# Norm roots on four columns, squares added on VectorE, reordered MLP tiles and a tail in rounded passes, in a three-layer sequence model

## Chip, cores and metric

The kernel runs on one core of one Trainium2 chip. The metric is the device time of one launch in microseconds (us), as the median of several runs. Engines in the profile: PE is TensorE (PEld its weight loads), DVE VectorE, ACT ScalarE, POOL GpSimd, SP SyncE, which issues most DMAs.

## The reference

x has 512 rows of 1024 features. Two blocks follow one another, then a third.

```python
for layer in range(2):
    u = rms_norm(h, g[0])
    u = attention_mixer(u, ...) if layer == 0 else rwkv7_mixer(u, ...)
    h = h + rms_norm(u, g[1])
    u = rms_norm(h, g[2])
    u = square(relu(u @ mlp_w1[layer])) @ mlp_w2[layer]    # 1024 -> 4096 -> 1024
    h = h + rms_norm(u, g[3])
# third block
proj = rms_norm(x, g_pre) @ w_in
y_s = glu(gelu(s5(s5_x)) @ w_glu) * silu(s5_g);   z_s = y_s @ w_bs
y_l = rg_lru(conv(lru_x)) * silu(lru_g);          z_l = y_l @ w_bl
merged = sigmoid(gate_s) * z_s + sigmoid(gate_l) * z_l
x = x + rms_norm(merged @ w_out, g_post)
x = x + (p @ w_ple) * sigmoid(x @ w_ple_gate)
```

`rms_norm(x, g)` is x * rsqrt(mean(x * x) + eps) * g with the mean over the 1024 features of a row. There are ten of them, numbered 0 to 9 here: 0 and 1 around attention, 2 and 3 around MLP 0, 4 and 5 around the RWKV mixer, 6 and 7 around MLP 1, 8 and 9 around the third block's mixers.

## The kernel before, in words

Everything is kept transposed: features on the 128 partitions, the 512 rows of x as columns. h, u and the like are eight tiles of 128x512 (`tile(buf, i)`). The code is written per engine, with semaphores; the order on each engine is the order of its code.

**Products.** `dense` (L538) computes one output tile after another in PSUM banks 0 and 1 in turn: for output tile j it runs over k input tiles x. All weights come through one stream of blocks of eight 128x128 units (512 KB) into a ring of four slots. SyncE loads block b once the output tile that last used slot b - 4 is done. For names in `SPLIT` a product is three passes on rounded fp32r operands (L561 to L563): weight high x input high, weight low x input high, weight high x input low. There ScalarE copies a block into `ring_hi` (`split_high`, L1053) and GpSimd subtracts it from the ring in place (`split_low`, L2047), two blocks ahead of use (`AHEAD`). Other names, r, k, rv, o, glu, w_bs, w_bl, w_out, ple and gate among them, are plain fp32 (L564), which the trace records as two matmuls per product. `lead` runs the first two output tiles (`LEAD`) together, input tile by input tile, so that each input tile can be used as soon as it exists.

**Norms.** ScalarE squares the eight tiles (`squares`, L1047), TensorE multiplies each by a 128x128 matrix of 1/1024 into bank 7, so that the mean stands on every partition for all 512 columns (`mean_square`, L599). ScalarE takes the root of 128x512 (`root_mean`, L1069), VectorE the reciprocal of 128x512 into bank 6 (`inverse_root`, L1516), and VectorE's `scaled` multiplies by it. For odd norms VectorE first adds the squares of tiles 1 to 6 to tile 0's (`sum_squares`), and TensorE takes two means (`summed_squares`, L607, and tile 7's). Even norms 0, 4 and 8 take eight. Norms 2 and 6 (`FOLDED`) are not applied before the up projection but after its relu and square: bank 6 then holds 1 / (mean + eps).

**MLP.** Up in two halves (a, b) of 16 output tiles, each followed by its half of down. In half a the lead interleaves the eight means of the folded norm with the two first output tiles (L617, L722). VectorE: `evacuate(j)` (L1722) multiplies relu(y) by y out of PSUM and frees the bank; `middle(j)` (L1728) scales by bank 6, waits for ScalarE's rounded copy `mid_high(j)`, and subtracts it. Its order in half a is: evacuate 0 and 1, add eps, reciprocal, then for j from 0 to 15 evacuate(j) from j = 2 on and middle(j) (L1736). ScalarE's order (L1218) is:

```python
for j in range(LEAD):
    positive(j)
for j in range(FT // 2):
    if j:
        split_high(b0 + j + AHEAD)
    if j >= LEAD:
        positive(j)
    mid_high(j)
```

**Tail.** After the recurrent parts come glu (8 output tiles, 4 products each), w_bs (8 x 4), w_bl (8 x 10), w_out (8 x 8), ple (8 x 2) and gate (8 x 8). In glu, tile 2x is the gate: ScalarE takes its sigmoid (`glu_gate`, L1467) between pieces of the decay work (`decay_rates`), VectorE multiplies it with tile 2x+1 out of PSUM, frees both banks with this one operation (L2011), and multiplies s5g by the product (L2013). During w_bs VectorE runs the LRU recurrence (L2019 to L2024), whose output w_bl reads. GpSimd merges gs and gl (L2139). w_out's output goes to `wbuf` (`take_out`, L1088), norm 9 is applied (`post_norm`, L1549), which gives h; gate reads h, and its output goes through sigmoid (L1494), a product (L2037), a sum (L2142) and a DMA.

## Time and profile before

| | us |
|---|---|
| median of 3 runs (2524.84 to 2527.57) | 2525.5 |
| the profiled execution, as timed | 2526.6 |
| its span in the profile | 2524.8 |
| TensorE busy | 2369.8 (94%) |
| VectorE busy | 1206.6 (48%) |
| ScalarE busy | 897.7 (36%) |
| GpSimd busy | 737.9 (29%) |

The mean granted clock of TensorE over the span is 0.981 of full speed. The span is one execution from first to last instruction; busy shares count instructions, and a matmul's end is modelled, so single matmuls overlap in the rows: what counts is the distance from start to start. A line number can be a helper's, so that all plain products stand at L564, and every weight split at L1058 and L2051. In the timeline, the bracket says how long the engine had been idle and what released it.

### The profile page before, as it was taken

Reading aid. Unit: us, or ns where it says so; the run is one execution under the profiler, and the core shown is the slowest. Engines: PE = TensorE matmul, PEld = TensorE weight load, DVE = VectorE, ACT = ScalarE, POOL = GpSimd, SP = SyncE. Lnnn points to the kernel's source line nnn. Section 1 sums busy time; section 2 is a strip of 40 time slices with the busy share of each in tenths; the row PEclk is TensorE's granted clock in tenths of the full one; section 3 lists DMA queues with packets and bytes.
Section 4 is the critical chain, followed back from the end, with each engine's and each line's share of the span. In section 5 each row is a group of like instructions: output and inputs, shape, how many; then the busy total and the mean of one; then the engine's idle time right before and its main releaser. Section 6 shows DMA issues by size and latency. Waiting matters only on the chain.

```text
span 2524.8 us, 49895 instructions
## 1 busy us (share of the span) xinstructions
PE 2369.8 (94%) x21416; PEld 1671.9 (66%) x21416; DVE 1206.6 (48%) x1987; ACT 897.7 (36%) x1598; POOL 737.9 (29%) x431
## 2 busy tenths in 40 slices
PE   7999899999889999988999998999997999999998
PEld 4876678888634467777777844888885766753443
DVE  6038342031243665556555525396314899726021
ACT  4248433233222434444444323355323222352021
POOL 3310334344200044343443202444432433330101
PEclk9999999999999999999999998999998999999999
DMA  4321222232212200000000011244222333222222
GB/s 146 105 63 60 67 84 84 100 97 86 90 50 75 68 16 10 10 10 10 4 9 10 18 64 49 99 161 156 92 99 73 112 109 117 85 82 75 75 75 75
DMA packets 49897, 181.00 MB, mean 72 GB/s; under 512 B 5600, under 2 KB 5856, under 8 KB 49440
## 3 DMA queue, kind: packets, MB, share of 16 engines
q1 hardware_dynamic: 46064, 166.95, 19.6%
q10 hardware_dynamic: 3632, 11.08, 1.1%
q8 instruction: 162, 2.65, 0.5%
q14 instruction: 39, 0.32, 0.0%
HBM read 167.45 MB, written 10.55 MB: 71 GB/s over the span
## 4 chain that ended last, share of the span: by engine, by line
PE 81%; issue 8%; DVE 5%; ACT 4%; POOL 1%; DMA 0%; POOLq 0%; ACTq 0%; DVEq 0%
PE ps L564 15%; PE ps L561 14%; PE ps L562 14%; PE ps L563 14%; PE ps L828 5%; PE ps L791 3%; PE ps L808 1%; PE ps L745 1%; PE ps L604 1%; PE ps L1007 1%; PE ps L819 1%; PE ps L657 1%; PE ps L945 1%; POOL ring_lo L2051 1%; PE ps L672 1%
## 5 line engine op out<-in xcount | busy, mean ns | idle before, releaser
L2051 POOL TENSOR_TENSOR ring_lo<-ring,ring_hi 128x1024 fp32r<-128x1024 f32 x198 | 481.6, 2440 | 881.8 <-ACT ring_hi L1058 881.7
L564 PE MATMUL ps<-arena,ring 128*128 128x512 f32 x1024 | 448.9, 597 | 20.6 <-DVE arena L1776 11.7
L563 PE MATMUL ps<-u_lo,ring_hi 128*128 128x512 f32 x968 | 385.6, 398 | 0.0
L564 PEld LDWEIGHTS ps<-arena,ring 128*128 128x128 f32 x1024 | 194.3, 191 | 272.8 <-issue 238.5
L1058 ACT ACTIVATE ring_hi<-ring 128x1024 fp32r<-128x1024 f32 x198 | 207.1, 1051 | 77.1 <-DMA ring<-in_wall 73.4
L561 PE MATMUL ps<-mlp_u_hi,ring_hi 128*128 128x512 f32 x512 | 211.8, 414 | 8.8 <-POOL ring_lo L2051 7.4
L563 PEld LDWEIGHTS ps<-u_lo,ring_hi 128*128 128x128 f32 x968 | 184.0, 190 | 43.6
L562 PE MATMUL ps<-mlp_u_hi,ring_lo 128*128 128x512 f32 x512 | 203.8, 398 | 0.0
L561 PE MATMUL ps<-mid_hi,ring_hi 128*128 128x512 f32 x512 | 203.4, 397 | 0.0
L563 PE MATMUL ps<-mid_lo,ring_hi 128*128 128x512 f32 x512 | 202.5, 396 | 0.0
L562 PE MATMUL ps<-mid_hi,ring_lo 128*128 128x512 f32 x512 | 202.5, 395 | 0.0
L1726 DVE TENSOR_TENSOR arena<-ps,arena 128x512 f32<-128x512 f32 (+1 forms) x64 | 44.2, 691 | 257.6 <-ACT arena L1209 257.6
L828 PE MATMUL ps<-ring 64*64 64x32 f32 x4608 | 150.9, 219 | 12.5 <-ACT ring L1355 9.1
L828 PEld LDWEIGHTS ps<-ring 64*64 64x64 f32 x4608 | 144.3, 135 | 25.3 <-issue 19.2
L2097 POOL TENSOR_TENSOR ring<-ring,consts 128x512 f32<-128x512 f32 x80 | 115.8, 1468 | 150.4 <-PE ps L791 124.8
L561 PE MATMUL ps<-in_u_hi,ring_hi 128*128 128x512 f32 x352 | 142.0, 403 | 6.9 <-DVE u_lo L1534 6.9
L562 PE MATMUL ps<-in_u_hi,ring_lo 128*128 128x512 f32 x352 | 139.9, 398 | 0.0
L561 PEld LDWEIGHTS ps<-mlp_u_hi,ring_hi 128*128 128x128 f32 x512 | 97.6, 191 | 37.9 <-issue 12.1
L562 PEld LDWEIGHTS ps<-mlp_u_hi,ring_lo 128*128 128x128 f32 x512 | 97.6, 191 | 27.1 <-issue 4.7
L561 PEld LDWEIGHTS ps<-mid_hi,ring_hi 128*128 128x128 f32 x512 | 96.2, 188 | 23.9 <-issue 0.5
L562 PEld LDWEIGHTS ps<-mid_hi,ring_lo 128*128 128x128 f32 x512 | 96.2, 188 | 23.5 <-issue 0.5
L563 PEld LDWEIGHTS ps<-mid_lo,ring_hi 128*128 128x128 f32 x512 | 96.2, 188 | 23.4
(395 smaller groups left out, 3893.3 us busy)
## 6 DMA issues: line engine op xcount, KB each, us to landing
ring<-in_wall SPq DMA_DIRECT2D x273, 512.0 KB, 3.4
s_tables<-arena ACTq DMA_DIRECT2D x16, 512.0 KB, 3.0
arena<-s_tables SPq DMA_DIRECT2D x16, 512.0 KB, 3.9
arena<-bias_lines SPq DMA_DIRECT2D x16, 448.0 KB, 4.3
arena<-in_lora SPq DMA_DIRECT2D x8, 384.0 KB, 3.1
h<-in_x SPq DMA_DIRECT2D x1, 2048.0 KB, 8.0
out<-arena ACTq DMA_DIRECT2D x8, 256.0 KB, 2.8
consts<-in_consts SPq DMA_DIRECT2D x1, 1280.0 KB, 14.2
```

The lines of the kernel that those rows point to most:

```text
L561: nc.tensor.matmul(y, w_hi, high, start=x == 0, stop=False)
L562: nc.tensor.matmul(y, w_lo, high, start=False, stop=False)
L563: return nc.tensor.matmul(y, w_hi, low, start=False, stop=x == k - 1)
L564: return nc.tensor.matmul(y, ring[:, at:at + P], rhs(x), start=x == 0, stop=x == k - 1)
L604: nc.tensor.matmul(bank(7), const("mean"), square_tile(n, x), start=x == 0, stop=x == DT - 1).then_inc(sem("sq_used"), 1)
L657: tr = nc.tensor.transpose(bank(4 + n % 2)[:, x * P:(x + 1) * P], p_sb[n % 4][:, SINK_AT + x * P:SINK_AT + (x + 1) * P], const("ident"))
L791: mm = nc.tensor.matmul(out[rows, at], a[rows, at], b[rows, at], start=True, stop=True)
L828: mm = nc.tensor.matmul(columns_of_level(out[rows, at], l, h), a[rows, at], columns_of_level(b[rows, at], l, h), start=True, stop=True)
L1058: nc.scalar.activation(ring_hi[:, slot], ring[:, slot], ACT.Copy).then_inc(sem("weights_high"), 1)
L1726: TT(mid[:, at], bank((t0 + j) % 2), relu[j % 2], ALU.mult).then_inc(y_taken, 1)
L2051: G.tensor_tensor(ring_lo[:, slot], ring[:, slot], ring_hi[:, slot].bitcast(F32), ALU.subtract).then_inc(sem("weights_split"), 1)
L2097: G.tensor_tensor(chunks(R[d]["LM"]), chunks(R[d]["L"]), mask("level", d * LEVELS + l), ALU.mult).then_inc(sem("level_masked"), 1)
```

## The change

1. Roots. The mean is taken with the squares as weights and one column of 1/1024 as the moving operand, four products of 128x1 per tile (`mean_columns`), so that bank 7 holds the mean of the 512 rows of x as 128 partitions x 4 columns. Root and reciprocal work on these four columns. `spread_root` brings them back: four products of the broadcast column (as weights, 128x128) with the unit matrix fill bank 6. The constant `mean` shrinks to four columns, and `ident` moves next to it.
2. Folded norms 2 and 6. Their squares go to `wbuf`, VectorE adds all eight (`sum_squares(first_norm)` ahead of its first evacuate), and TensorE takes one mean, halfway through output tile 2, and spreads the root halfway through tile 3.
3. MLP half a. ScalarE splits block 3 right after its first two relus; `middle` and `mid_high` run two tiles behind `evacuate`.
4. Glu. VectorE multiplies s5g by the sigmoid first, then by the second tile out of PSUM; ScalarE's sigmoid frees its bank itself.
5. Tail. w_out, ple and gate join `SPLIT`: their 18 weight blocks are split, and the merged tiles, p and h are split into high and low parts. w_out's output goes to a buffer `late`, since `wbuf` holds the high parts. The root of norm 9 is spread after ple's first tile.

```diff
-SPLIT = {"qk", "v", "attn_out", "w_in", ..., "down1b"}
+SPLIT = {"qk", "v", "attn_out", "w_in", ..., "down1b",
+         "w_out", "ple", "gate"}
...
+def summed(n):
+    return DT - 1 if n in FOLDED else DT - 2 if n % 2 else 0
...
             def mean_square(n, x):
                 pe.wait_ge(sem("sq_ready"), DT * n + x + 1)
                 if x == 0 and n:
                     pe.wait_ge(sem("rms_ready"), n)
-                nc.tensor.matmul(bank(7), const("mean"), square_tile(n, x),
-                                 start=x == 0, stop=x == DT - 1).then_inc(sem("sq_used"), 1)
+                mean_columns(square_tile(n, x), x == 0, x == DT - 1)
+
+            def mean_columns(squares, first, last):
+                for b in range(BLOCKS):
+                    mm = nc.tensor.matmul(bank(7)[:, b:b + 1], squares[:, b * P:(b + 1) * P], const("mean", 0, 1),
+                                          start=first and b == 0, stop=last and b == BLOCKS - 1)
+                mm.then_inc(sem("sq_used"), 1)
+
+            def spread_root(n):
+                pe.wait_ge(sem("root_inverted"), n + 1)
+                for b in range(BLOCKS):
+                    mm = nc.tensor.matmul(bank(6)[:, b * P:(b + 1) * P], root_inverse[:, b:b + 1].to_broadcast([P, P]),
+                                          const("ident"), start=True, stop=True)
+                mm.then_inc(sem("rstd_ready"), 1)
...
+            def folded_root(n):
+                def between(j):
+                    if j == LEAD:
+                        pe.wait_ge(sem("sq_summed"), sums_before(n + 1))
+                        pe.wait_ge(sem("rms_ready"), n)
+                        mean_columns(square_tile(n, 0), True, True)
+                    if j == LEAD + 1:
+                        spread_root(n)
+                return between
...
-                up("a", lead=split_tile(n + 1, first_norm))
+                up("a", lead=split_tile(n + 1), midway=folded_root(first_norm))
...
-            dense("w_out", lambda x: tile(gs, x),
-                  rhs_ready=lambda j, x: pe.wait_ge(sem("merged"), x + 1) if j == 0 else None, midway=summed_squares(9))
+            dense("w_out", lambda x: (tile(in_u_hi, x), tile(gs_lo, x)),
+                  rhs_ready=lambda j, x: pe.wait_ge(sem("merged_split"), x + 1) if j == 0 else None, midway=summed_squares(9))
             mean_square(9, DT - 1)
-            pe.wait_ge(sem("p_loaded"), 16)
-            dense("ple", lambda x: pT[:, x * SEQ:(x + 1) * SEQ])
-            dense("gate", lambda x: tile(h, x),
-                  rhs_ready=lambda j, x: pe.wait_ge(sem("h_ready"), 4 * DT + x + 1) if j == 0 else None)
+            pe.wait_ge(sem("p_split"), 1)
+            dense("ple", lambda x: (tile(pT_hi, x), tile(pT_lo, x)), after=lambda j: spread_root(9) if j == 0 else None)
...
+            dense("gate", lambda x: (tile(in_u_hi, x), tile(gs_lo, x)), lead=h_parts)
...
             def root_mean(n):
                 act.wait_ge(sem("sq_used"), means_before(n + 1))
-                nc.scalar.activation(rstd[:, :], bank(7), ACT.Sqrt, bias=const("eps", 0, 1)).then_inc(sem("rms_ready"), 1)
+                nc.scalar.activation(root, bank(7)[:, 0:BLOCKS], ACT.Sqrt, bias=const("eps", 0, 1)).then_inc(sem("rms_ready"), 1)
...
                         for j in range(LEAD):
                             positive(j)
-                        for j in range(FT // 2):
-                            if j:
+                        split_high(b0 + 1 + AHEAD)
+                        for j in range(LEAD, FT // 2 + LEAD):
+                            if j < FT // 2:
                                 split_high(b0 + j + AHEAD)
-                            if j >= LEAD:
                                 positive(j)
-                            mid_high(j)
+                            mid_high(j - LEAD)
...
             def glu_gate(x):
-                if x >= 2:
-                    act.wait_ge(sem("s5_gated"), x - 1)
-                nc.scalar.activation(sgt[x % 2], bank(at % 2), ACT.Sigmoid).then_inc(sem("glu_sigmoid"), 1)
+                if x >= 1:
+                    act.wait_ge(y_taken, at)
+                nc.scalar.activation(sgt[x % 2], bank(at % 2), ACT.Sigmoid).then_inc(y_taken, 1)
...
+            take_out("w_out", 9, late, splits=2)
+            b0 = FIRST_BLOCK["gate"]
             for x in range(DT):
                 take_tile("ple", x, tile(gl, x))
+                if x in (1, 3):
+                    split_high(b0 + x // 2)
+            for x in range(DT):
+                act.wait_ge(sem("h_ready"), 4 * DT + x + 1)
+                nc.scalar.activation(tile(in_u_hi, x), tile(h, x), ACT.Copy).then_inc(sem("h_high"), 1)
+                if x == 3:
+                    split_high(b0 + 2)
+            split_high(b0 + 3)
...
             def inverse_root(n):
                 dve.wait_ge(sem("rms_ready"), n + 1)
-                V_.reciprocal(bank(6), rstd[:, :]).then_inc(sem("rstd_ready"), 1)
-                dve.wait_ge(sem("rstd_ready"), n + 1)
+                V_.reciprocal(root_inverse, root).then_inc(sem("root_inverted"), 1)
...
                     if half == 0:
+                        sum_squares(first_norm)
                         for j in range(LEAD):
                             evacuate(part, j)
                         dve.wait_ge(sem("sq_used"), means_before(first_norm + 1))
-                        TS(rstd[:, :], bank(7), NORM_EPS, None, ALU.add).then_inc(sem("rms_ready"), 1)
+                        TS(root, bank(7)[:, 0:BLOCKS], NORM_EPS, None, ALU.add).then_inc(sem("rms_ready"), 1)
                         inverse_root(first_norm)
-                        for j in range(FT // 2):
-                            if j >= LEAD:
+                        for j in range(LEAD, FT // 2 + LEAD):
+                            if j < FT // 2:
                                 evacuate(part, j)
-                            middle(part, j)
+                            if j == LEAD:
+                                dve.wait_ge(sem("rstd_ready"), first_norm + 1)
+                            middle(part, j - LEAD)
...
             for x in range(XT):
+                dve.wait_ge(y_taken, t0 + 2 * x + 1)
+                TT(tile(s5g, x), tile(s5g, x), sgt[x % 2], ALU.mult).then_inc(sem("glu_scaled"), 1)
+                dve.wait_ge(sem("glu_scaled"), x + 1)
                 dve.wait_ge(y_ready, t0 + 2 * x + 2)
-                TT(sgt[x % 2], bank((t0 + 2 * x + 1) % 2), sgt[x % 2], ALU.mult).then_inc(y_taken, 2)
-                TT(tile(s5g, x), tile(s5g, x), sgt[x % 2], ALU.mult).then_inc(sem("s5_gated"), 1)
+                TT(tile(s5g, x), tile(s5g, x), bank((t0 + 2 * x + 1) % 2), ALU.mult).then_inc(y_taken, 1)
...
+            split_low(b0)
+            split_low(b0 + 1)
+            for x in range(DT - 2):
+                pool.wait_ge(sem("h_high"), x + 1)
+                G.tensor_tensor(tile(gs_lo, x), tile(h, x), tile(in_u_hi, x).bitcast(F32), ALU.subtract
+                                ).then_inc(sem("h_split_pool"), 1)
+            for x in range(2, DT):
+                split_low(b0 + x)
             for x in range(DT):
                 pool.wait_ge(sem("gated"), x + 1)
                 G.tensor_tensor(tile(gl, x), tile(gl, x), tile(h, x), ALU.add).then_inc(sem("final"), 1)
```

Left out of the diff: the merged tiles' and p's split (ScalarE copies, VectorE and GpSimd subtract, during w_bl), the last two h tiles' subtraction on VectorE, the placing of the other gate splits (blocks 4 to 7 behind the gate's own sigmoids), and the waits' new counts.

## Rows read from the trace of the kernel before

**Rows 1.** The page: busy shares, and the chain by engine.
```profile
PE 2369.8 (94%) x21416; PEld 1671.9 (66%) x21416; DVE 1206.6 (48%) x1987; ACT 897.7 (36%) x1598; POOL 737.9 (29%) x431
...
PE 81%; issue 8%; DVE 5%; ACT 4%; POOL 1%; DMA 0%; POOLq 0%; ACTq 0%; DVEq 0%
```

**Rows 2.** Windows view: busy us (count) by engine, PEclk, DMA share, GB/s.
```profile
400.00:500.00 100.00, 100.00 (x430) 80.57 (x429) 4.96 (x8) 26.58 (x31) 42.83 (x18) 1.00 0.25 88
688.00:692.00 4.00, 4.00 (x5) 1.68 (x6) 4.00 (x7) 1.45 (x3) 0.00 (x0) 0.50 0.00 0
1568.00:1573.00 5.00, 4.76 (x11) 3.80 (x12) 2.70 (x4) 1.71 (x3) 4.23 (x3) 0.50 0.00 0
```

**Rows 3.** Timeline, tail: start, us, engine, line, operation, [idle before <- releaser].
```profile
2391.23 0.69 DVE L2031 TENSOR_TENSOR arena<-arena,ps 128x512 f32<-128x512 f32 x1 [7.91 <-PE ps L564]
...
2391.93 6.65 SPq L456 DMA_DIRECT2D ring<-in_wall  x2
2392.00 1.26 POOL L2139 TENSOR_TENSOR arena<-arena 128x512 f32<-128x512 f32 x1 [7.34 <-DVE arena L2031]
...
2448.84 0.69 ACT L1073 ACTIVATE rstd<-ps,consts 128x512 f32<-128x512 f32 x1 [0.73 <-PE ps L604]
...
2462.39 55.09 PE L564 MATMUL ps<-h,ring 128*128 128x512 f32 x128
```

**Rows 4.** Lines and page: cost of one operation (ns), and of a load (us).
```profile
L2051 POOL TENSOR_TENSOR ring_lo<-ring,ring_hi 128x1024 fp32r<-128x1024 f32 x198 | 481.6, 2440 | 881.8 <-ACT ring_hi L1058 881.7
...
L1058 ACT ACTIVATE ring_hi<-ring 128x1024 fp32r<-128x1024 f32 x198 | 207.1, 1051 | 77.1 <-DMA ring<-in_wall 73.4
...
ring<-in_wall SPq DMA_DIRECT2D x273, 512.0 KB, 3.4
...
L1686 DVE RECIPROCAL small<-small 128x1 f32<-128x1 f32 x64 | 10.1, 158 | 52.3 <-ACT arena L1156 51.9
...
L1067 ACT ACTIVATE small<-consts 128x1 f32<-128x1 f32 x1 | 0.2, 205 | 0.0
```

**Rows 5.** Timeline, norm 1: mean, root, reciprocal, first scaled tile.
```profile
296.77 1.13 PE L604 MATMUL ps<-u,consts 128*128 128x512 f32 x2 [0.69 <-ACT u L1051]
...
298.65 3.36 DVE L1519 RECIPROCAL ps<-rstd 128x512 f32<-128x512 f32 x1 [7.67 <-ACT rstd L1073]
...
302.05 1.41 DVE L1523 SCALAR_TENSOR_TENSOR arena<-arena,cols,ps 128x512 f32<-128x512 f32 x2
```

**Rows 6.** Timeline, attention: small fp32 matmuls back to back.
```profile
168.45 1.09 PE L657 MATMUL ps<-consts,arena 128*128 128x128 f32 x8
169.47 1.09 PE L672 MATMUL ps<-arena 128*64 128x128 f32 x16
```

**Rows 7.** Timeline, the squares and means of norm 4.
```profile
687.93 10.01 PE L604 MATMUL ps<-sq,consts 128*128 128x512 f32 x16 [6.88 <-ACT sq L1051]
...
694.09 1.28 DVE L1557 TENSOR_TENSOR h<-h,arena 128x512 f32<-128x512 f32 x2
```

**Rows 8.** Timeline, the first tiles of MLP 0.
```profile
307.16 0.74 DVE L1561 SCALAR_TENSOR_TENSOR u_lo<-h,cols,mlp_u_hi 128x512 fp32r<-128x512 f32 x1
...
309.08 0.74 DVE L1561 SCALAR_TENSOR_TENSOR u_lo<-h,cols,mlp_u_hi 128x512 fp32r<-128x512 f32 x1
...
326.92 0.50 PE L561 MATMUL ps<-mlp_u_hi,ring_hi 128*128 128x512 f32 x1 [0.71 <-DVE arena L1726]
...
336.46 0.48 PE L561 MATMUL ps<-mlp_u_hi,ring_hi 128*128 128x512 f32 x1 [3.70 <-POOL ring_lo L2051]
```

**Rows 9.** Timeline, glu: the gates on ACT, and what TensorE waits for.
```profile
2265.61 8.83 PE L564 MATMUL ps<-arena,ring 128*128 128x512 f32 x16 [3.53 <-DVE arena L2011]
...
2279.01 0.60 ACT L1472 ACTIVATE arena<-ps 128x512 f32<-128x512 f32 x1
...
2291.23 9.29 PE L564 MATMUL ps<-arena,ring 128*128 128x512 f32 x21 [0.84 <-DVE arena L2011]
...
2329.88 6.28 PE L564 MATMUL ps<-arena,ring 128*128 128x512 f32 x14 [2.12 <-DVE arena L2024]
```

97 lines of the change are left out of this document (74 added, 23 removed).

## The prediction

> **What bounds the kernel now.** I read the page first, for the busy shares and the chain. TensorE is busy for 94% of the span and holds 81% of the chain that ended last; no other engine is above 48% [rows 1]. So time can come from two places: fewer or cheaper TensorE passes, and stretches in which TensorE waits for another engine. The windows view prices the passes. In a dense stretch of the MLP, where each product is three rounded passes, 430 passes fill 100 us at full clock: 0.2326 us a pass, 0.698 us a product. The gate projection has 64 products in plain fp32, each recorded as two matmuls, 128 in 55.09 us: 0.86 us a product [rows 2, 3]. Then the timeline around each place the diff touches, for what ends TensorE's waits there: the norms' roots, the first MLP tiles, the glu gates [rows 5, 7, 8, 9].
>
> **Cheaper passes in the tail.** w_out, ple and gate (64, 16 and 64 products) go from 0.86 to 0.698 us: 144 x 0.1625 = 23.4 us, all on TensorE's path, which runs there almost without a gap [rows 3]. What it costs:
>
> Each of the 18 weight blocks now needs a copy on ScalarE (1.05 us) and a subtraction on GpSimd (2.44 us) [rows 4]. A w_out tile takes 8 x 0.698 = 5.6 us, more than either, and both engines are nearly idle there (GpSimd has 1.26 us per tile) [rows 3]. A slot is refilled three tiles (16.7 us) before its next use; two loads issued together take up to 6.65 us to issue and about 3.4 us to land [rows 3, 4], so 6.7 + 3.4 + 1.05 + 2.44 = 13.6 us fits. Cost zero; without this cover it is a rival below. The merged tiles' split lies behind the other tiles of w_bl: tile 7 is merged at 2393.3 [rows 3], its two parts are there 1.4 us later, and the first output tile wants them at 2391.2 + 7 x 0.698 = 2396.1. Nothing. The p split and its wait lie in w_bl too.
>
> w_out with its mean now takes 57.6 us (2391.2 to 2448.84 [rows 3]): 55.0 of products, 2.6 of means and hand-over. I keep 2.8 beside 64 x 0.698 = 44.7: 47.5, a gain of 10.1 us.
>
> From there, ple and gate now take 13.75 + 55.1 = 68.7 us [rows 3]. After: ple 11.2, the spread of root 9 inside it 1.1 (priced below), gate 44.7. And one new wait: h's high parts stand on ScalarE behind all eight ple evictions. The last ends some 0.9 us after TensorE's last ple product, then copy 0.63 and GpSimd's subtraction 1.27, so the gate's first product waits 2.9 us. From then on tile parts come every 1.27 us against 2 x 0.698 = 1.40 us of products, so nothing more is late; GpSimd's splits of gate blocks 2 and 3 end just as tiles 2 and 3 want them. The final additions queue behind split 7, but 1.27 against 5.6 us per tile is caught up before tile 7. 59.9 us, a gain of 8.8. Tail: 18.9 us.
>
> **Roots.** Now, from the mean's last matmul to the first scaled tile: square root over 512 columns 0.69, reciprocal 3.36, hand-overs: 297.90 to 302.05, 4.15 us [rows 3, 5]. After: square root on four columns 0.20 (the 128x1 row), reciprocal 0.16 (128x1) [rows 4], spread of four 128x128 fp32 products, that is eight records: eight of that shape take 1.09 us [rows 6]; with 0.15 of hand-overs 1.6 us. It saves 2.55 us per exposed root.
>
> The mean's own price changes: two records of 512 columns (1.13 with the drain [rows 5]) become eight that load 128x128 weights and stream one column. No row shows that shape. Upper end: the same loads with 128 columns, 1.09 us [rows 6]. Lower end: sixteen loads of 64 columns take 1.09 us too [rows 6], so half, 0.55. I take 1.0, the nearest row's, and the means cost nothing and save nothing. At half clock the upper end would be 2.2 us; this matters for norms 0, 4 and 8, whose eight means follow a TensorE pause of 6.9 us and begin at half clock (0.50 [rows 2]).
>
> Speaking for the cheap end, in a sentence of its own: the Trainium skill (TensorE: Matmul & The Clock Gate, LDWEIGHTS) puts a weight load at columns / 1.2 ns without regard to the array's clock, 107 ns, an estimate of 0.86 us for eight, by which the ten sets that lie behind dense work would give 1.4 us more; no row here has loads as the bound at half clock.
>
> Norms 3 and 4: root 3 comes 2.55 us earlier. Then squares and means: before, the first three means run slow and all end at 697.9, while VectorE's last h is ready at 695.4 (one per 1.26 us) [rows 7]. With means at 1.0 to 1.3 us VectorE's pace holds and the last mean comes 1.7 us after h instead of 2.6: 0.9 gained. Root 4 saves 2.55, less 0.7 for a spread that may still run slow. Sum 5.3 us; norms 7 and 8 repeat the shape, 5.3 us. Norm 0 keeps its table load and its means; its 2.55 is taken as 2.5. Together 13.1. Norm 9's root is in the tail, norms 1 and 5 come next.
>
> **MLP's first tiles.** The lead (two output tiles at once) goes from 305.4 to 326.0; once the clock is full it is TensorE's own pace: six passes (1.40) and two mean records (0.86), 2.25 us per input tile [rows 2, 3]. Now the means leave: 1.40 us, and VectorE's three operations, 1.92 us per tile (307.16 to 309.08 [rows 8]), bind. Root 1 at 299.5; the last split ends about 16 us after it, 315.5; TensorE's lead ends at 317.0 (it begins at half clock as before, and VectorE's pace hides what that costs). Then a new wait: VectorE first adds seven squares, each 0.69 like the two-operand work of [rows 3] and 0.03 of hand-over, 5.1 us, and only then evicts tile 0, so tile 2 starts at 321.4 instead of 326.9; a wait of 4.4 us where 0.71 stood. The 3.70 us wait before tile 3 goes: it came from a weight split that ScalarE held behind the first middle product and so behind the 3.36 us reciprocal [rows 8]; the split now stands ahead, and is done by 322. The mean (1.0) and the spread (1.1) lie inside tiles 2 and 3. Tile 4 starts at 321.4 + 11.2 + 2.1 = 334.7 instead of 336.46 + 5.6 = 342.0: 7.4 us for norm 1 and MLP 0. At the end of the half, two middle products more are left to do (4.2 us); the third down block is then split at 10.7 us after the last up tile and wanted at 11.2: hidden, by little.
>
> MLP 1 shows the same two waits (two of each in the trace; one stands in [rows 8]), but there the 3.7 us wait was followed by 5 us at half clock (0.50 [rows 2]); without it 2.4 us more, 9.8. Whether the new 4.4 us wait drops the clock is open: of the two waits of 3.7 us one did, one did not. I charge half of 2.4 to each MLP. 6.2 + 8.6 = 14.8 us.
>
> **Glu.** Tile 2x+2 now waits until VectorE has taken both tiles of pair x (0.84 us a time, 3.53 at the first) [rows 9]. After, ScalarE's sigmoid frees the bank. But ScalarE, with its table loads, gives its third gate at 2279.6 whatever TensorE does (2279.01 + 0.60 [rows 9], behind decay work and two table loads), so tile 6 starts at 2279.65, two tiles end at 2286.5, and w_bs starts there instead of 2291.23: 4.6. VectorE's recurrence, for which w_bl waits at 2329.88 [rows 9], starts right behind the last glu product and moves along. I take 4.5 us.
>
> **Sum.** 18.9 + 13.1 + 14.8 + 4.5 = 51.3 us against the profiled execution's 2526.6 (span 2524.8 and 1.8 around it): 2475.3. The runs' median is 2525.5, 1.1 lower, so 2474.2 us.
>
> **Rivals.** A: the small means are dear at half clock, 2.2 us a set. Then norms 4 and 8 are TensorE-bound: eight sets 17.6 us where ten stood, so each pair of norms gives -2 instead of 5.3, and norm 0 about -2 instead of 2.5: 19 us lost, 2493. For: their lead-in is cold in the rows, 0.50. Against: attention's small fp32 products keep 0.136 us a record [rows 6], which half clock would not allow, between waits of their own. Chance 0.12.
>
> The Trainium skill's load rule above (TensorE: Matmul & The Clock Gate, LDWEIGHTS) speaks against A: by it no set would exceed the 0.86 us at either clock.
>
> B: the clock holds at full through the new waits, the h parts are on time, and the means cost 0.55: 2.4 + 2.9 + 3 more, 2466. Chance 0.18.
>
> C, slower: the weight splits set the tail's pace. If a block's load, copy and subtraction came one after another after each tile with no run ahead in the ring, a block would take 6.65 + 1.05 + 2.44 = 10.1 us: 18 x 10.1 = 182 us where 144 x 0.86 = 124 stand, +58 against 32.4 gained elsewhere, 2551. It decides once a block takes over 124 / 18 + 32.4 / 18 = 8.7 us. For: before tile 3 of the MLP just this chain held TensorE for 3.70 us. Against: dense MLP stretches split a block per 5.6 us with no gap [rows 2]. Chance 0.02.
>
> D: little changes, because the new waits (h parts, adds of squares) eat what the passes give: they would have to cost 50 us and I count 12. Chance 0.01.
>
> The forecast itself has 0.67. The likeliest case gives the time. The range takes in B's 2466 and most of the way to A, since a moderate price of the means is likelier than its end: 2463 to 2490. A measurement here tells 0.2%, 5 us, from no change. Faster by more: all but C and D, 0.97; within 0.01; slower 0.02.
>
> **What would show it.** The 128 gate records become 192, about 0.233 us apart, and the tail from the last w_bl tile to the end shrinks by 19 us. DVE reciprocals of 128x512 for norms vanish (ten, 33.6 us). The gap between a mean's end and the first scaled tile is 1.6 us. Before MLP tile 2 TensorE waits some 4.4 us for VectorE, before tile 3 not at all. Before the gate projection it waits about 3 us for GpSimd. I am wrong if the means at norms 4 and 8 come more than 1.3 us apart, if a w_out tile takes over 5.7 us, or if the clock falls in more places than before.

## The result, and the profile after

The changed kernel takes 2504.05 us (median of 4 runs, 2502.5 to 2506.35) where the kernel before took 2525.39 beside it: a ratio of 0.9915, 95% interval 0.9897 to 0.9932. It is faster by 21 us; 51 had been forecast, and the time lies outside the range. The profiled execution took 2503.01 us, with a span of 2501.2. From the timelines of both kernels, each stretch from TensorE's first instruction of one stage to that of the next, in us:

| stretch | before | after | gained | forecast |
|---|---|---|---|---|
| start to first qk product (norm 0) | 28.63 | 30.38 | -1.8 | 2.5 |
| to norm 1's first mean | 263.64 | 264.80 | -1.2 | 0 |
| to norm 3's first mean (norm 1, MLP 0) | 379.61 | 376.98 | 2.6 | 6.2 |
| to r's first product (norms 3, 4) | 37.74 | 37.64 | 0.1 | 5.3 |
| to norm 5's first mean | 813.40 | 810.85 | 2.5 | 0 |
| to norm 7's first mean (norm 5, MLP 1) | 383.37 | 381.31 | 2.1 | 8.6 |
| to w_in's first product (norms 7, 8) | 33.50 | 34.52 | -1.0 | 5.3 |
| to w_out's first product (glu, w_bs, w_bl) | 451.34 | 447.32 | 4.0 | 4.5 |
| to the end (tail) | 133.6 | 117.4 | 16.2 | 18.9 |

The gains add up to 23.5 (the two spans differ by 23.6), the forecasts to 51.3. The tail and glu came nearly as worked out. The norms and the MLPs, 27.9 us of the forecast, gave 2.0.

The page after: TensorE's share of busy time and of the chain hardly moved, which tells nothing of this; the answers stand in the windows and the timeline. The mean granted clock over the span fell from 0.981 to 0.976.
```profile
span 2501.2 us, 50825 instructions
...
PE 2366.9 (95%) x21828; PEld 1747.2 (70%) x21828; DVE 1198.8 (48%) x2011; ACT 921.9 (37%) x1633; POOL 796.2 (32%) x456
...
PE 79%; issue 9%; DVE 5%; ACT 4%; POOL 2%; DMA 0%; POOLq 0%; ACTq 0%; DVEq 0%
```

The norms, in TensorE's timeline after. These answer to [rows 5, 7]: L626 is the small mean, eight records to a set (one input tile); L634 the spread, which brings the root back to 128x512.
```profile
9.16 13.79 PE L626 MATMUL ps<-consts,sq 128*128 128x1 f32 x64 [9.16 <-ACT sq L1102]
24.85 2.07 PE L634 MATMUL ps<-consts,small 128*128 128x128 f32 x8 [1.91 <-DVE small L1597]
299.71 1.05 PE L626 MATMUL ps<-consts,u 128*128 128x1 f32 x8 [0.69 <-ACT u L1102]
301.33 2.08 PE L634 MATMUL ps<-consts,small 128*128 128x128 f32 x8 [0.57 <-DVE small L1597]
680.25 1.05 PE L626 MATMUL ps<-consts,u 128*128 128x1 f32 x8 [1.44 <-ACT u L1102]
685.78 13.81 PE L626 MATMUL ps<-consts,sq 128*128 128x1 f32 x64 [2.76 <-ACT sq L1102]
```
Eight sets of norm 4 take 13.81 us, 1.73 a set, where eight old means took 10.0 [rows 7]; a single set behind dense work takes 1.05. The spread takes 2.08 us at norms 0 and 1.

Windows after (busy us and count by engine, then PEclk, DMA share, GB/s): norm 1's spread, norm 4's sets, tile 2 of MLP 0 in two parts, tile 2 of MLP 1, down a of MLP 1 behind its new wait, the gate's start.
```profile
301.00:303.40 2.40, 2.07 (x8) 1.78 (x8) 0.18 (x1) 1.00 (x2) 1.32 (x1) 0.56 0.33 131
685.78:699.59 13.81, 13.81 (x64) 13.73 (x64) 7.45 (x12) 4.41 (x7) 0.00 (x0) 0.50 0.00 1
327.00:332.00 5.00, 4.87 (x12) 3.80 (x13) 0.67 (x2) 0.00 (x0) 1.69 (x1) 0.50 0.00 0
332.00:337.00 5.00, 5.00 (x27) 4.24 (x26) 0.58 (x3) 0.60 (x1) 0.00 (x0) 1.00 0.00 0
1552.00:1557.50 5.50, 4.72 (x11) 3.74 (x12) 1.32 (x3) 0.00 (x0) 2.33 (x1) 0.51 0.00 0
1660.00:1665.00 5.00, 5.00 (x15) 4.03 (x16) 4.86 (x6) 1.11 (x2) 2.44 (x1) 0.68 0.66 249
2446.80:2452.00 5.20, 5.17 (x15) 3.79 (x16) 5.00 (x4) 5.15 (x7) 5.20 (x4) 0.67 0.01 4
```
TensorE runs at 1.2 GHz (0.50, half clock) through all of norm 4's sets, busy for the whole window and waiting for nothing. Norm 0's sets take as long (13.79 us), but there the trace's clock reads 1.00; it records no fall before 161.3 us. That norm 0 ran at half clock is read from the pace of its records alone (0.213 us from start to start, as at norm 4).

The timeline around MLP 0's first tiles, VectorE, GpSimd and TensorE, and the one new wait of MLP 1. They answer to [rows 8]:
```profile
319.05 7.43 DVE L1620 TENSOR_TENSOR arena<-arena 128x512 f32<-128x512 f32 x7
```
```profile
323.16 5.53 POOL L2143 TENSOR_TENSOR ring_lo<-ring,ring_hi 128x1024 fp32r<-128x1024 f32 x2 [18.74 <-ACT ring_hi L1109]
```
```profile
327.13 0.79 PE L578 MATMUL ps<-mlp_u_hi,ring_hi 128*128 128x512 f32 x1 [5.63 <-DVE arena L1805]
...
1659.98 0.80 PE L578 MATMUL ps<-mid_hi,ring_hi 128*128 128x512 f32 x1 [2.57 <-POOL ring_lo L2143]
```
The seven additions take 7.43 us, TensorE waits 5.63 us for them and the eviction behind them, and then works 5 us at half clock. The 3.70 us wait before tile 3 is gone.

The tail. TensorE's wait before the gate, and VectorE's additions to h beside GpSimd's weight split:
```profile
2446.83 0.50 PE L578 MATMUL ps<-in_u_hi,ring_hi 128*128 128x512 f32 x1 [2.84 <-POOL gs_lo L2244]
```
```profile
2436.81 0.69 DVE L1636 TENSOR_TENSOR h<-h,arena 128x512 f32<-128x512 f32 x1
2437.41 0.74 DVE L1600 SCALAR_TENSOR_TENSOR arena<-arena,cols,ps 128x512 f32<-128x512 f32 x1
2438.07 2.25 DVE L1636 TENSOR_TENSOR h<-h,arena 128x512 f32<-128x512 f32 x1
```
```profile
2437.25 2.52 POOL L2143 TENSOR_TENSOR ring_lo<-ring,ring_hi 128x1024 fp32r<-128x1024 f32 x1 [9.08 <-ACT ring_hi L1109]
```

### The profile page after: what moved, and what is told of

The parts are those of the page before. It is cut to its first block, busy times and chain, and to the rows that moved or that the text cites. A ratio compares the mean times of both kernels' runs of the same rounds, so it can differ in the third digit from the quotient of the medians.

```text
span 2501.2 us, 50825 instructions
## 1 busy us (share of the span) xinstructions
PE 2366.9 (95%) x21828; PEld 1747.2 (70%) x21828; DVE 1198.8 (48%) x2011; ACT 921.9 (37%) x1633; POOL 796.2 (32%) x456
## 4 chain that ended last, share of the span: by engine, by line
PE 79%; issue 9%; DVE 5%; ACT 4%; POOL 2%; DMA 0%; POOLq 0%; ACTq 0%; DVEq 0%
PE ps L578 14%; PE ps L579 14%; PE ps L580 14%; PE ps L581 11%; PE ps L871 5%; PE ps L834 3%; PE ps L626 2%; POOL ring_lo L2143 2%; PE ps L851 1%; PE ps L788 1%; PE ps L1052 1%; PE ps L862 1%; PE ps L697 1%; PE ps L712 1%; PE ps L988 1%
## 5 line engine op out<-in xcount | busy, mean ns | idle before, releaser
L2143 POOL TENSOR_TENSOR ring_lo<-ring,ring_hi 128x1024 fp32r<-128x1024 f32 x216 | 525.3, 2439 | 923.7 <-ACT ring_hi L1109 923.5
L581 PE MATMUL ps<-arena,ring 128*128 128x512 f32 x864 | 381.3, 601 | 13.3 <-DVE arena L1858 7.6
L581 PEld LDWEIGHTS ps<-arena,ring 128*128 128x128 f32 x864 | 164.8, 192 | 226.5 <-issue 201.5
L1109 ACT ACTIVATE ring_hi<-ring 128x1024 fp32r<-128x1024 f32 x216 | 226.1, 1052 | 94.5 <-DMA ring<-in_wall 90.7
L578 PE MATMUL ps<-mlp_u_hi,ring_hi 128*128 128x512 f32 x512 | 206.5, 403 | 20.4 <-DVE arena L1805 11.2
L578 PE MATMUL ps<-in_u_hi,ring_hi 128*128 128x512 f32 x480 | 193.7, 404 | 5.6 <-POOL gs_lo L2244 2.8
L579 PE MATMUL ps<-in_u_hi,ring_lo 128*128 128x512 f32 x480 | 190.5, 397 | 0.0
L871 PEld LDWEIGHTS ps<-ring 64*64 64x64 f32 x4608 | 144.3, 135 | 23.9 <-issue 18.4
L578 PEld LDWEIGHTS ps<-in_u_hi,ring_hi 128*128 128x128 f32 x480 | 90.9, 189 | 41.5 <-issue 13.0
```

What stands on the lines that cost most here:

```text
L578: nc.tensor.matmul(y, w_hi, high, start=x == 0, stop=False)
L579: nc.tensor.matmul(y, w_lo, high, start=False, stop=False)
L581: return nc.tensor.matmul(y, ring[:, at:at + P], rhs(x), start=x == 0, stop=x == k - 1)
L871: mm = nc.tensor.matmul(columns_of_level(out[rows, at], l, h), a[rows, at], columns_of_level(b[rows, at], l, h), start=True, stop=True)
L1109: nc.scalar.activation(ring_hi[:, slot], ring[:, slot], ACT.Copy).then_inc(sem("weights_high"), 1)
L2143: G.tensor_tensor(ring_lo[:, slot], ring[:, slot], ring_hi[:, slot].bitcast(F32), ALU.subtract).then_inc(sem("weights_split"), 1)
```

## The experiments

Diffs are against the changed kernel unless said, cut at `...`. "The pair 3, 4" is the time from norm 3's last mean set (the one with the 1.44 us wait) to r's first product, 29.55 us after and 29.69 before; from norm 3's first set it is 8.09 more (37.64). "The pair 7, 8" is the same from norm 7's last set to w_in's first product, 26.43 after and 25.45 before. Medians are of 4 runs, each set beside fresh runs of the kernel before.

**The same kernel again**, as a yardstick.

> The changed kernel once more, unchanged, as a yardstick for the variants. Theory: where it loses more than the variants explain (attention 264.8 us from the first qk product to norm 1's mean against 262.3 to 262.7 in three variants with the same code there, 1.7 us between w_bl and gate), the clock falls at places that differ from one execution to the next; then this profile shows another clock row there, and the time stays at 2500 to 2506 us. Rival: those losses belong to this program; then the same segments come out within 0.3 us again, and 2504 us.

2501.9 us, ratio 0.9899 (0.9882 to 0.9916). Attention took 262.87 us here, not 264.80: the theory. The 1.7 us between w_bl and gate came again (125.37 us both times; 123.66 in evens_wide): there the rival, as far as two profiles tell. It is one fall of the clock behind w_bl's 2.12 us wait (0.58 from 2322 to 2326 in the first profile of the changed kernel). So the changed kernel's own medians lie 2 us apart, and a variant must move the time by more than that, or a segment must carry the verdict.

**The tail alone.** Against the kernel before: only the rounded passes of w_out, ple and gate.
```diff
-SPLIT = {"qk", "v", "attn_out", "w_in", "up0a", ..., "down1b"}
+SPLIT = {"qk", "v", "attn_out", "w_in", "up0a", ..., "down1b", "w_out", "ple", "gate"}
```
The operands of the three products are split as in the change.

> The kernel before with w_out, ple and gate in rounded passes and nothing else of the change (all ten norms with their 512-column means, roots and reciprocals). Theory: the tail gives what its passes give less one wait for h's parts. The prediction had 18.9 us for it, and the two traces show 16.2 us from the start of w_out to the end (133.6 us before, 117.4 after), so 16 to 19 us under the kernel before: 2507 to 2509 us. Rival: the tail gave less by itself, and part of its 16 us came from norm 9's cheap root and from the glu gates; then 12 us or less, 2513 us or more. By the theory the rest of the change together gives only 3 to 5 us of the 32 predicted.

2507.1 us, ratio 0.9933 (0.9916 to 0.9949): 18.4 us under the 2525.5 beside it, and 116.2 us from w_out's first product (2388.35) to the end (2504.5) against 133.6. The theory: nearly the whole gain of the change is the tail's, and the rest, forecast at 32 us, gives about 3 to 5 (2507.1 against the changed kernel's 2504.05 and 2501.9).

**Norms 0, 4, 8 full width again.**
```diff
+WIDE = (0, 4, 8)
...
-                mean_columns(square_tile(n, x), x == 0, x == DT - 1)
+                if n in WIDE:
+                    nc.tensor.matmul(bank(7), const("mean"), square_tile(n, x),
+                                     start=x == 0, stop=x == DT - 1).then_inc(sem("sq_used"), 1)
+                else:
+                    mean_columns(square_tile(n, x), x == 0, x == DT - 1)
...
```
Root and reciprocal of these three norms are full width again too.

> The changed kernel, with norms 0, 4 and 8 (the three whose eight means follow a pause of TensorE) on 512-column means, roots and reciprocals again. Theory: at half clock a small mean set takes 1.73 us and the spread 2.08, and that eats the 2.55 us of the short root and more. Norm 0's first product comes 1.75 us earlier again; from norm 3's mean to r's first product (29.55 us in the changed kernel) falls by 2 to 3 us, and the same at norms 7 and 8: 6 to 7 us in all, 2497 to 2498. Rival: VectorE's h and ScalarE's squares set the pace there and the means only fill the gaps; then the long roots cost 2.5 us each, 2509 to 2511.

2491.19 us, ratio 0.9871 (0.9853 to 0.9889). The first qk product comes 1.74 us earlier, the pair 3, 4 takes 1.56 less, the pair 7, 8 2.26 less: 5.6 us, a little under the theory; the rival, 2509 us or more, is out. The whole time fell by 11 to 13 us, 6 more than the theory had. The other 5 to 7 us lie where both programs are the same (0.4 to 2.4 in attention, 1.3 to 3.3 in the recurrent stage, 1.7 in w_bl), and the edit is not shown to give them: adds_pool below, with norms 0, 4 and 8 as in the changed kernel, has the 123.66 us in w_bl too. The segments carry the verdict. In the seven profiles of kernels with small means at norms 4 and 8 and nothing added there, the pair 3, 4 takes 29.55 to 30.81 us and the pair 7, 8 26.25 to 26.43; in the four with full width at both (this one, best_pool, best_wide, best_first) 27.01 to 28.34 and 24.02 to 24.21. TensorE's timeline, norms 3 and 4, and windows over norm 4's means:
```profile
676.24 1.36 PE L633 MATMUL ps<-consts,u 128*128 128x1 f32 x8 [1.44 <-ACT u L1115]
...
683.00 9.55 PE L625 MATMUL ps<-sq,consts 128*128 128x512 f32 x16 [2.76 <-ACT sq L1115]
704.23 2.07 PE L584 MATMUL ps<-arena,ring 128*128 128x512 f32 x2 [11.68 <-DVE arena L1877]
```
```profile
683.00:687.00 4.00, 4.00 (x5) 1.75 (x6) 4.00 (x7) 1.38 (x3) 0.00 (x0) 0.50 0.00 0
687.00:693.00 6.00, 5.55 (x12) 1.54 (x10) 3.44 (x6) 3.44 (x6) 0.00 (x0) 1.00 0.00 0
```
The 512-column means start at half clock as the small ones do, and come back to full clock on the way.

**Is it the clock?** The sets are small in both the fast and the slow places, but the places differ. So work was added, ahead of norms 4 and 8:
```diff
+            def warm():
+
+                for i in range(WARM):
+                    nc.tensor.matmul(bank(5), const("ident"), const("iota", 0, SEQ), start=i == 0, stop=i == WARM - 1)
...
+            warm()
             for x in range(DT):
                 mean_square(4, x)
```
WARM is 4, and norm 8 has the same call.

> The changed kernel, with four dense products of constants into a bank that nobody reads, issued by TensorE in the pause ahead of norm 4's and ahead of norm 8's first mean set (work added, nothing removed). Theory: a small mean set costs 1.73 us because the clock is at half, so with a warm start the eight sets take 1.05 to 1.3 us each as long as the clock holds, 8.5 to 10.5 us for eight in place of 13.81, and the spread 1.05 to 1.2 in place of 2.08; from norm 3's mean to r's first product 34 to 36 us in place of 37.6. Part 2 of it: if one-column products do not hold the clock up, it falls again within the sets, and the last of them and the spread are back at 1.73 and 2.08. Rival: the price lies in the loads or in the wait for squares; then 1.73 us a set all through, and 0 to 1 us is lost for the added products.

2499.43 us, ratio 0.9892 (0.9874 to 0.9910). With work added, the pair 3, 4 takes 26.92 us (2.6 less) and the pair 7, 8 24.73 (1.7 less). TensorE's timeline, and windows over norm 4's sets:
```profile
680.99 5.29 PE L642 MATMUL ps<-consts 128*128 128x512 f32 x8
686.12 8.97 PE L627 MATMUL ps<-consts,sq 128*128 128x1 f32 x64
695.66 2.08 PE L635 MATMUL ps<-consts,small 128*128 128x128 f32 x8 [0.57 <-DVE small L1605]
```
```profile
690.00:691.00 1.00, 1.00 (x11) 1.00 (x10) 1.00 (x3) 0.69 (x2) 0.00 (x0) 1.00 0.00 0
691.00:692.00 1.00, 1.00 (x9) 1.00 (x8) 0.36 (x1) 0.74 (x2) 0.00 (x0) 0.77 0.00 0
692.00:693.00 1.00, 1.00 (x6) 1.00 (x7) 0.00 (x0) 0.36 (x1) 0.00 (x0) 0.50 0.00 0
```
Both parts of the theory. The same sets in the same place fall from 13.81 to 8.97 us when they start at full clock. The first six sets (48 records) run at full clock, 0.112 us from start to start; at 691.5 the clock falls to 0.50, with TensorE busy and nothing waited for, and the last two run at 0.213 us from start to start. The spread behind is back at 2.08. So the price of a set is the clock's. Why the clock falls among the sets is not shown; it was at full, with TensorE busy, for 6.8 us before.

**Work between the sets.** As keep_warm, with a dense product behind each set but the last, at norms 4 and 8:
```diff
                 mean_square(4, x)
+                if x < DT - 1:
+                    nc.tensor.matmul(bank(5)[:, 0:SEQ // 2], const("ident"), const("iota", 0, SEQ // 2), start=True, stop=True)
```

> As keep_warm, and one dense product of 256 columns behind each of the first seven sets of norms 4 and 8. Theory: the clock then holds through all eight sets (granted clock 0.9 or more between 686 and 700 us), a set and its filler take 1.05 + 0.43 = 1.5 us, eight sets 11.5 to 12.5 us, and the spread 1.05 to 1.2 us: 1.5 to 3 us less per pair of norms than the changed kernel, 2497 to 2501 us. Rival: the clock falls in spite of the fillers, a set with filler then takes 2.6 us, eight of them 20 us, and the kernel is 10 us or more slower.

2509.66 us, ratio 0.9938 (0.9919 to 0.9956): the rival, 10 us slower than keep_warm and 6 to 8 than the changed kernel. The clock fell in spite of the fillers, at 689.6; L627 is a set, L782 a filler:
```profile
688.28 0.68 PE L782 MATMUL ps<-consts 128*128 128x256 f32 x2
688.79 1.00 PE L627 MATMUL ps<-consts,sq 128*128 128x1 f32 x8
689.65 1.20 PE L782 MATMUL ps<-consts 128*128 128x256 f32 x2
690.65 1.71 PE L627 MATMUL ps<-consts,sq 128*128 128x1 f32 x8
```
The old 512-column means did better in this spot: they end at full clock and take 9.5 to 10.6 us for eight (six profiles).

**The folded norms, three ways.** First, norms 2 and 6 full width, their means inside the lead as before, the new order of the tiles kept:
```diff
+WIDE = (2, 6)
...
-                up("a", lead=split_tile(n + 1), midway=folded_root(first_norm))
+                up("a", lead=split_tile(n + 1, first_norm), midway=None if first_norm in WIDE else folded_root(first_norm))
```
In this call `split_tile` takes a 512-column mean per input tile.

> The changed kernel, with norms 2 and 6 as before: their means on TensorE inside the lead of the MLP's first product, full-width root by VectorE's power; the new order of evictions, splits and middles stays. Theory: the 5.6 us wait for VectorE before tile 2 and the 5 us at half clock behind it come from the seven additions. Here the lead is some 4.5 us longer (means of 0.86 us per input tile), tile 2 starts near where it does now, with no wait over 1 us and no half clock, and the small mean and spread (2.0 us) are gone: 4 to 5 us per MLP, 2494 to 2496. Rival: the order alone makes the wait, or the full-width reciprocal ahead of the middles opens the 3.7 us wait again; then within 2 us of the changed kernel.

2494.02 us, ratio 0.9878 (0.9861 to 0.9894). Tile 2 starts at 325.74 behind a wait of 0.71 us, and from norm 1's first mean to norm 3's it takes 373.94 us (376.98 and 375.69 in the changed kernel's two profiles), from norm 5's to norm 7's 378.69 (381.31 and 381.49). The theory's mechanism; of its 4 to 5 us per MLP 2 to 3 came. That the median still lies at the theory's 2494 is luck: the rest of the 8 to 10 us under the changed kernel lies in stages that the edit does not touch. Second, GpSimd adds, between its weight splits 3 and 4 of the product:
```diff
+            def add_squares(n):
+                for x in range(1, DT):
+                    pool.wait_ge(sem("sq_ready"), DT * n + x + 1)
+                    if x >= 2:
+                        pool.wait_ge(sem("sq_summed"), sums_before(n) + x - 1)
+                    G.tensor_tensor(square_tile(n, 0), square_tile(n, 0), square_tile(n, x), ALU.add
+                                    ).then_inc(sem("sq_summed"), 1)
```

> The changed kernel, with the seven additions of norms 2 and 6 on GpSimd, one behind each square while the lead runs, in place of VectorE behind the lead. Theory: GpSimd's 1.26 us an addition fits under the lead's 1.9 us per input tile, so that TensorE waits only some 1.5 us before tile 2 and the clock holds: 4.1 us and 2.5 us per MLP, 2491 to 2493. Rival: GpSimd's additions hold VectorE's own two-operand work beside them (2.2 to 2.8 us in place of 0.7 where the trace of after shows the two together), the lead's VectorE pace of 1.9 us per tile goes to 3 us or more, and the gain is given back in the lead: 2500 or more.

2495.11 us, ratio 0.9887 (0.9870 to 0.9903). Tile 2's wait is down to 0.71 us and the clock holds, MLP 0's stretch takes 374.27 us, 1.4 to 2.7 less, and MLP 1's 379.21, 2.1 to 2.3 less: about a third of the theory's 6.6 per MLP. The rest is the rival's: TensorE waits 0.7 to 1.3 us for VectorE at input tiles of the lead. Here too part of the 7 to 9 us of the median lies elsewhere. VectorE's timeline in the lead: L1603, with one SBUF and one PSUM tensor, keeps its time, the lines with two SBUF tensors are held beside GpSimd's addition.
```profile
311.40 1.77 DVE L1643 SCALAR_TENSOR_TENSOR u_lo<-h,cols,mlp_u_hi 128x512 fp32r<-128x512 f32 x1
313.09 0.73 DVE L1603 SCALAR_TENSOR_TENSOR arena<-arena,cols,ps 128x512 f32<-128x512 f32 x1
313.75 1.11 DVE L1639 TENSOR_TENSOR h<-h,arena 128x512 f32<-128x512 f32 x1
```
```profile
310.91 1.71 POOL L2155 TENSOR_TENSOR arena<-arena 128x512 f32<-128x512 f32 x1 [1.91 <-ACT arena L1105]
312.83 1.48 POOL L2155 TENSOR_TENSOR arena<-arena 128x512 f32<-128x512 f32 x1 [0.21 <-ACT arena L1105]
```
Third, the additions stay on VectorE, but GpSimd's split beside them is held back:
```diff
+HELD = 3
...
+            def split_after_sums(first, end, n):
+                for b in range(first, first + RING):
+                    if b == first + HELD:
+                        pool.wait_ge(sem("sq_summed"), sums_before(n + 1))
+                    split_low(b)
+                split_stream(first + RING, end)
```

> The changed kernel, with GpSimd's weight split of the MLP's fourth block waiting until the seven additions are done. Theory: the last addition (2.65 us of the 7.43 for seven in MLP 0, the other six 0.8 each) is held by GpSimd's two splits beside it (5.53 us at 323.16). Held back, seven additions take 5.0 to 5.6 us, TensorE's wait before tile 2 falls from 5.6 to 3.5 to 3.9 us, 3 to 4 us for both MLPs: 2500 to 2502 us. Rival: the additions wait for each other, not for GpSimd; then 7.4 us for seven again, and the split, now later, opens a wait before tile 3: 2504 or more.

2499.89 us, ratio 0.9885 (0.9868 to 0.9901). Seven additions take 5.46 us, TensorE waits 3.70 in MLP 0, as the theory had it, and 4.03 in MLP 1:
```profile
317.36 5.46 DVE L1621 TENSOR_TENSOR arena<-arena 128x512 f32<-128x512 f32 x7
```
```profile
323.47 0.80 PE L579 MATMUL ps<-mlp_u_hi,ring_hi 128*128 128x512 f32 x1 [3.70 <-DVE arena L1806]
```
So 1.9 of the 5.63 us wait was GpSimd's hold on VectorE's last addition, and the rest the additions themselves. The clock fell behind the shorter wait too (0.50 from 323.47 to 328.5).

**The middles catch up.**
```diff
+MIDDLES = {2: (0,), 3: (1,), 4: (2, 3), 5: (4, 5), **{j: (j,) for j in range(6, 16)}}
...
-                        for j in range(LEAD, FT // 2 + LEAD):
-                            if j < FT // 2:
-                                evacuate(part, j)
+                        for j in range(LEAD, FT // 2):
+                            evacuate(part, j)
                             if j == LEAD:
                                 dve.wait_ge(sem("rstd_ready"), first_norm + 1)
-                            middle(part, j - LEAD)
+                            for m in MIDDLES[j]:
+                                middle(part, m)
```
ScalarE's `mid_high` follows the same order.

> The changed kernel, but the middle products of a first MLP half, which run two tiles behind, catch up at tiles 4 and 5 (two middles each), so that none is left over behind the last up tile. Theory: in MLP 1 the two leftovers push VectorE's turn-table phases and with them ScalarE's weight splits 4 us back; that is the 2.57 us wait at 1659.98 and the clock of 0.73 behind it, down a taking 93.87 us where 89.74 stood before. It falls back to 89.6 to 90: 4 us less, 2500 us. MLP 0, with no tables there, does not change. Rival: the wait comes from the tables themselves, whose start is set by ScalarE's table load or the DMA; then the 2.57 us stays and the time with it.

2501.61 us, ratio 0.9898 (0.9881 to 0.9914). Down a of MLP 1 takes 89.73 us (1636.74 to 1726.47) where the changed kernel takes 93.87 and the kernel before 89.74, with no wait in it: the theory's mechanism and size. It holds in every other kernel: 93.3 to 94.0 us in the eight further profiles with the change's order of middles, 89.7 in the four of the last experiment, which do without it. The whole time fell by 0.3 to 2.4 us against the two medians of the changed kernel, so for the time alone it is inconclusive.

**Glu as before.** The change's edit of the gates is taken back, nothing else.

> The changed kernel with the glu gates as before (VectorE takes both tiles of a pair, w_bs waits for them). Theory: from w_in's first product to the wait ahead of w_bl it took 389.99 us before and takes 384.98 now, so the glu edit gives 5.0 us (4.5 predicted): 2509 us, a wait of 3.53 us at glu's tile 2 again. Rival: part of the 5 us is a clock that fell elsewhere; then 2 to 3 us, 2506 to 2507.

2507.2 us, ratio 0.9924 (0.9907 to 0.9941), with the 3.52 us wait at glu's tile 2 again. From w_in's first product to the wait ahead of w_bl 388.48 us against 384.98: 3.5 us, between theory (5.0) and rival (2 to 3). The medians say 3 to 5.

**Together.** Three kernels with norms 0, 4 and 8 full width, and one with norm 0 alone. WIDE are the norms at full width, ADDED those with one mean, of squares that GpSimd adds; the order is that of the middles:
```python
# best_pool:  WIDE = (0, 4, 8)        ADDED = (2, 6)        order catch_up
# best_wide:  WIDE = (0, 2, 4, 6, 8)  ADDED = ()            order catch_up
# best_first: WIDE = (0, 2, 4, 6, 8)  ADDED = ()            order of before, split_high(b0 + 1 + AHEAD) ahead
# best_all:   WIDE = (0,)             ADDED = (2, 4, 6, 8)  order catch_up
```

> Three edits of this study together on the changed kernel: norms 0, 4 and 8 full width again, the folded norms' squares added by GpSimd inside the lead, the middles catching up. Theory: the three causes are separate and add up. By the segments (norms 0, 4, 8: 6 us; MLP 0 and 1 by GpSimd's additions: 2.2 us each; down a of MLP 1: 4 us) 14 to 15 us under the changed kernel's 2502 to 2504, plus what clock falls they avoid elsewhere: 2484 to 2489 us, faster than before and after. Rival: they give the same time twice (the shorter waits only bring the next wait forward); then 2490 to 2495, no better than one edit alone.

> As best_pool, but norms 2 and 6 full width with their means inside the lead, as before the change; so only the odd norms keep the small root. Theory: folding costs more than it gives as written: folded_wide alone was 1 us faster than adds_pool alone; here 2483 to 2489 us and within 2 us of best_pool. Rival: the full-width reciprocal (3.36 us) stands ahead of the middles and, with the middles now catching up at tiles 4 and 5, VectorE is late for tile 5 or 6; then a new wait of 1 us or more there and 2490 or more.

> As best_wide, but the middles in the order of before (middle j in the same round as eviction j, middles 0 and 1 ahead of eviction 2); of the reordering only ScalarE's weight split ahead of the middles is kept. Theory: the 3.70 us wait before tile 3 came from that split alone, as the prediction had it; then no wait at tile 3, no lag at the end of the half, and the time of best_wide within 2 us. Rival: the order of evictions was needed too: eviction 2 now stands behind the reciprocal and two middles, and TensorE waits 1 to 4 us before tile 4 in both MLPs; 2 to 8 us more than best_wide.

> As best_pool, but norms 4 and 8 also take one small mean, of squares that GpSimd adds one by one behind ScalarE (norm 0 stays full width). Theory: the eight cold sets (1.73 us each) shrink to one, but that one, the spread (2.08 us) and one addition more still follow the last square, and GpSimd's additions hold VectorE's two-operand work beside them (h and the post-norm's additions, 0.68 alone, 2.2 to 2.8 beside GpSimd): from norm 3's mean to r's first product 36 to 39 us where evens_wide has 36.08, so 0 to 6 us slower than best_pool in all. Rival: no such hold where ScalarE sets the pace; then 34 us there and 4 us faster than best_pool.

| kernel | us (range) | ratio, interval |
|---|---|---|
| best_pool | 2487.61 (2485.4 to 2489.5) | 0.9848, 0.9831 to 0.9865 |
| best_wide | 2486.4 (2483.1 to 2487.07) | 0.9847, 0.9830 to 0.9864 |
| best_first | 2487.73 (2485.31 to 2488.21) | 0.9848, 0.9831 to 0.9866 |
| best_all | 2495.69 (2492.55 to 2497.23) | 0.9879, 0.9861 to 0.9897 |

The first three are equal within their ranges, 38 to 40 us under the kernel before and 14 to 18 under the changed one, whose interval lies wholly above theirs. best_first needs the least: rounded passes in the tail, the new glu gates, the small root on the odd norms alone, and one weight split moved ahead. In both MLPs it had no wait at tile 4 and 0.16 us at tile 3: for the 3.70 us wait of [rows 8] it was enough to put ScalarE's weight split ahead, as the prediction read it; the order of evictions was not needed there. best_all is 8 us slower than best_pool: both pairs of norms lose 3.2 to 3.4 us, since one small mean at half clock (1.87 us) waits for GpSimd's seven additions, 1.63 us each, and VectorE's additions to h are held to 1.10 beside them:
```profile
680.95 11.43 POOL L2174 TENSOR_TENSOR arena<-arena 128x512 f32<-128x512 f32 x7 [21.93 <-ACT arena L1118]
```
```profile
692.43 1.87 PE L634 MATMUL ps<-consts,arena 128*128 128x1 f32 x8 [15.53 <-POOL arena L2174]
```

## Why the prediction was right, and where it was wrong

**Cheaper passes in the tail: right.** The copies and subtractions of the weights hid as worked out, w_out with its mean took 47.85 us (47.5 forecast), the wait for h's parts 2.84 (2.9), ple's part with that wait 15.2. Two terms were missing. Behind the 2.84 us wait the clock stood at 0.67 for 5 us, and the gate took 46.9 us (2446.83 to 2493.7), not 44.7. And VectorE's additions to h took 2.2 us beside GpSimd's splits; that was covered by ple. 16.2 of 18.9 us.

**Roots: the step that failed.** "I take 1.0, the nearest row's, and the means cost nothing and save nothing" holds at full clock (0.95 to 1.05), and the spread of 1.1 as well (1.05 to 1.16). At half clock they are 1.73 and 2.08. For the pair 3, 4 the timelines give it term by term: root 3 came 2.47 us earlier (2.55 forecast), from norm 4's last set to r's first product it took 10.21 us instead of 11.68 (1.47 gained, 1.85 forecast), and the eight sets took 13.81 us instead of 10.01, a loss of 3.80 where 0.9 gained had been forecast.

Rival A had this, with 2.2 us a set, and got 0.12. The argument against it was that attention's small products keep 0.136 us a record; but the sets of norms 4 and 8 (norm 0's by their pace) start at half clock [rows 2, 7], stay there for all of their 13.8 us, and leave the spread there too. keep_warm shows that even a start at full clock lasts for six of the eight sets only. Each of the three norms loses what the short roots gain: -2.7 us for norms 0, 3, 4, 7 and 8 together against 13.1. A's sum for these five norms, -6 us, stood nearer to that than the forecast's, partly by luck: its terms for a pair (2.55 + 1.85 - 7.6) give -3.2, not the -2 it says, and its 2.2 us a set was too dear. Even A's 2493 us lies under the measured time, since the MLPs failed as well.

The rule of the Trainium skill (TensorE: Matmul & The Clock Gate, LDWEIGHTS) that the prediction set against A, columns / 1.2 ns for a weight load (an estimate of 107 ns for 128 columns) without regard to the clock, agrees within 5% with the trace at full clock, where the records of a set start 0.112 us apart, and does not hold at half, where they start 0.213 us apart (13.81 us for 64).

**MLP's first tiles: right in kind, mis-sized in three terms.** The 3.70 us wait went, and a wait for VectorE's additions came. (1) The additions were priced 5.1 us and took 7.43: 5.46 with GpSimd held back, so the hold on VectorE (2.0 us) was the missing term. (2) The clock fell behind the wait in both MLPs, charged at half: 1.2 us more each. The wait was 5.6 us, not 4.4; in split_held it was 3.70. (3) "Hidden, by little" for the third down block was wrong in MLP 1, where the turn tables, which stand between the middles and the splits on VectorE and ScalarE, move with the middles: 2.57 us of wait and 1.6 of half clock, which catch_up took away. The prediction looked at MLP 0's queues only, where it was hidden. Beside these, norm 1's spread took 2.08 us for 1.1. 4.7 us came of 14.8.

**Glu: right,** 3.5 to 4.0 us of 4.5.

Together the norms fell 15.8 us short, the MLPs 10.1, the tail 2.7 and glu 0.5, 29.1 in all; stages that the change does not touch came out 1.3 us faster, and 27.8 us were missing.

What the prediction named as signs fits: it said it would be wrong if the means at norms 4 and 8 came more than 1.3 us apart (1.73), and if the clock fell in more places than before (it does behind both waits for the additions and in down a of MLP 1). The direction was never in doubt, since the tail alone gives it.

## What to carry to other kernels

Price a replacement at the clock of the place where it runs. A shorter chain of small matmuls behind a pause can cost more than the long operation that it replaces, because TensorE comes back to full clock during the long operation (norms 4 and 8 of the kernel before) and may stay at half through the small ones. When work is moved to VectorE or GpSimd, look for operations with two SBUF operands on the other of the two in the same microseconds. When an order is shifted in a function used twice, follow the queues of both uses.
